# Hybrid encoder trunk: the forget gate's prefix low-rank columns ride in the keys' moving operand

## The edit

The 16 low-rank columns join the keys' weights: `wk_hi` and `wk_lo` hold two halves of 256 + 8 columns for every slice, and every key product becomes two of 264 columns into two banks. The 112 separate low-rank products are gone. The low-rank result now lies with tokens on partitions, so VectorE copies it into `lr_tok` (high, low and high parts), TensorE transposes it, and ScalarE copies it to `lrt_parts`. Three pairs of banks stand where four single banks were, so a block waits for the decayed keys of the block three before it. The low-rank weights are loaded on ScalarE's queue and scaled ahead of the first product; the first block's low rank and decay steps are one slot earlier, the own tokens' low-rank product one slot later.

```diff
-FORGET = [1, 2] + [2 * n - 1 for n in range(2, PRE)]
+FORGET = [0, 2] + [2 * n - 1 for n in range(2, PRE)]
-K_BANK = (0, 1, 5, 6)
-LR_BANK = (2, 7)
+KH, KC = KW // 2, (KW + RANK) // 2
+K_PAIRS = ((5, 6), (0, 1), (2, 3))
+LOGITS_BANK, OWN_LOGITS_BANKS = 7, (7, 3)
...
-            wk_hi, wk_lo = sb("wk_hi", [P, KT, KW], f32r, ph), sb("wk_lo", [P, KT, KW], f32r, ph)
+            wk_hi, wk_lo = sb("wk_hi", [P, KT, 2, KC], f32r, ph), sb("wk_lo", [P, KT, 2, KC], f32r, ph)
...
                 for k in ks:
                     kk = h * HK + k
-                    for j, (xt, wt) in enumerate(((hi, wk_hi), (hi, wk_lo), (lo, wk_hi))):
-                        ins = pe.matmul(bank[K_BANK[n % 4]][:, :], xt[slot][:, k], wt[:, kk], start=kk == 0 and j == 0, stop=kk == KT - 1 and j == 2)
+                    for x_lo, w_lo in sides:
+                        for c, b in enumerate(K_PAIRS[n % 3]):
+                            ins = pe.matmul(bank[b][:, 0:KC], (hi, lo)[x_lo][slot][:, k], (wk_hi, wk_lo)[w_lo][:, kk, c],
+                                            start=kk == 0 and (x_lo, w_lo) == (0, 0), stop=kk == KT - 1 and (x_lo, w_lo) == sides[-1])
                 return ins
...
-            def low_rank_of(n, h):
-                ...
-                    ins = pe.matmul(out, lr_pre[:, kk], parts[slot][:, :, k], start=kk == 0, stop=kk == KT - 1)
+            def low_rank_turned(n):
+                pe.wait_ge(s_lrtlo, n + 1)
...
+                pe.transpose(bank[K_PAIRS[n % 3][0]][0:6 * RANK, TURNED_AT:TURNED_AT + P], lr_tok[:], ident[:]).then_inc(s_lrturn, 1)
...
                         if (n, j) == (0, 0):
+                            pe.wait_ge(s_lrhi, 1)
                             pe.wait_ge(s_hi, ITEM["wk", 0] + 1)
+                            keys_of(0, 0, range(2), ((0, 0), (1, 0)))
+                            pe.wait_ge(s_lrlo, 1)
                             wait_item(pe, ITEM["wk", 0])
+                            keys_of(0, 0, range(2), ((0, 1),))
...
                 if h == 0:
-                    ge(pe, s_kdec, n - 3)
+                    ge(pe, s_kdec, n - 2)
...
                 keys_of(n, h, range(2))
+                if s == 1:
+                    low_rank_turned(0)
                 side(s - 1)
-                keys_of(n, h, range(2, HK))
+                keys_of(n, h, range(2, 6))
+                if s == 1:
+                    squares_of(1)
+                    forget_product(0)
+                turned(s)
+                keys_of(n, h, range(6, HK)).then_inc(s_used, 1)
...
             act.dma_start(norm[:], norms).then_inc(s_norm, 16)
+            act.dma_start(lr_raw[:], w_lr).then_inc(s_lrw, 16)
...
             def low_rank_taken(n):
                 lr_done(dve, n)
                 dve.wait_ge(s_ssq, n + 1)
-                dve.tensor_reduce(lrt[:, n % 2], bank[LR_BANK[n % 2]][0:2 * RANK, 0:2 * P].rearrange("p (a t) -> p t a", a=2), AX.X, ALU.add).then_inc(s_lrsum, 1)
...
-                dve.tensor_copy(lrt_parts[0:2 * RANK, n % 2], lrt[:, n % 2]).then_inc(s_lrthi, 1)
...
+                dve.tensor_copy(turn(0).bitcast(f32r), products).then_inc(s_lrthi, 1)
+                dve.tensor_copy(turn(2).bitcast(f32r), products)
...
                 dve.wait_ge(s_lrthi, n + 1)
-                dve.tensor_tensor(lrt_parts[2 * RANK:4 * RANK, n % 2], lrt[:, n % 2], lrt_parts[0:2 * RANK, n % 2].bitcast(f32), ALU.subtract).then_inc(s_lrtp, 1)
+                dve.tensor_tensor(turn(1).bitcast(f32r), products, turn(0), ALU.subtract).then_inc(s_lrtlo, 1)
```

More of the change, by code:

```diff
@@ L108, in pair_bank @@
     return 2 * (1 - p % 2)
[L112 removed]
+FORGET = [0, 2] + [2 * n - 1 for n in range(2, PRE)]
 DECAY = [f + 1 for f in FORGET[:-1]] + [FORGET[-1] + 2]
[L115 to L116 removed]
+KH, KC = KW // 2, (KW + RANK) // 2
+K_PAIRS = ((5, 6), (0, 1), (2, 3))
+LOGITS_BANK, OWN_LOGITS_BANKS = 7, (7, 3)
+TURNED_AT, SQUARES_COL, WINDOW_SQUARES_COL = KC, KC, (KC + P, 0)
 WINDOW_AT = (2, AT["outer"] + 3)
@@ L120 @@
 SQUARES_AT, MEANS_AT, ROOTS_AT, U_AT = (3, 4), (4, 5), (4, 6), (5, 7)
-ROOT_BANK, ROOT_COL = (5, 6), (8, 0)
+ROOT_BANK, ROOT_COL = (6, 6), (KC + 8, 0)
 GLA_AT = AT["q"] + 1
@@ L202, in build_trunk @@
             v_t = sb("v_t", [P, 2, OWN], f32, ph)
-        lr_pre, lr_own = sb("lr_pre", [P, KT, 2 * RANK], f32r), sb("lr_own", [P, KT, 2 * RANK], f32r)
+        lr_own = sb("lr_own", [P, KT, 2 * RANK], f32r)
+        win_sum, lr_tok = sb("win_sum", [P, OTH]), sb("lr_tok", [P, 6 * RANK])
         norm, bg, bg_half = sb("norm", [P, 2, KT]), sb("bg", [P, N_GATE]), sb("bg_half", [P, N_GATE])
@@ L214, in build_trunk @@
         lrt_own, lrt_tmp = sb("lrt_own", [2 * RANK, OWN]), sb("lrt_tmp", [2 * RANK, OWN])
-        win_sum, root_diag = sb("win_sum", [P, OTH]), sb("root_diag", [P, 2, OTH // 2])
+        root_diag = sb("root_diag", [P, 2, OTH // 2])
         root_mean, root = sb("root_mean", [P, 2]), sb("root", [P, 2])
@@ L245, in build_trunk @@
             la, edec, kdec = (sb(n, [P, KW], f32, ph) for n in ("la", "edec", "kdec"))
-            lrt, lrt_parts = sb("lrt", [2 * RANK, 2, P], f32, ph), sb("lrt_parts", [6 * RANK, 2, P], f32r, ph)
+            lrt_parts = sb("lrt_parts", [6 * RANK, 2, P], f32r, ph)
         with ExitStack() as ph:
@@ L313, in build_trunk, with key_banks @@
             sb("big_end", [P, 16], f32, big)
-        sb("wk_place", [P, 2 * KT * KW])
+        sb("wk_place", [P, 2 * KT * 2 * KC])
         banks = ctx.enter_context(nc.psum_tensor("banks", [P, 8, 512], f32))
         bank = [banks[:, i] for i in range(8)]
+        def key_banks(n):
+            a, b = K_PAIRS[n % 3]
+            return banks[:, a:b + 1]
         s_raw = [sem(f"raw{i}_loaded") for i in range(NRAW + NWIDE + NEARLY)]
@@ L336, in build_trunk @@
         s_lhi = sem("forget_log_hi_done")
-        s_lrthi, s_lrtop = sem("prefix_lr_hi_done"), sem("prefix_lr_hi_doubled")
-        s_lrsum = sem("prefix_lr_halves_added")
+        s_lrthi, s_lrtlo, s_lrturn = sem("prefix_lr_hi_done"), sem("prefix_lr_lo_done"), sem("prefix_lr_turned")
         s_lparts, s_lrtp = sem("forget_log_parts_done"), sem("prefix_lr_parts_done")
@@ L499, in _, with keys_of @@
         def _(pe):
-            def keys_of(n, h, ks):
+            def keys_of(n, h, ks, sides=((0, 0), (0, 1), (1, 0))):
                 slot = HL[ITEM["x", n, h]] % NHL
@@ L520, in squares_of @@
                 for h in range(2):
-                    ins = pe.matmul(bank[LR_BANK[n % 2]][:, 2 * P:2 * P + 2], red[:, n % 2, h], ones[:, 0:2], start=h == 0, stop=h == 1)
+                    ins = pe.matmul(bank[K_PAIRS[n % 3][1]][:, SQUARES_COL:SQUARES_COL + 2], red[:, n % 2, h], ones[:, 0:2], start=h == 0, stop=h == 1)
                 ins.then_inc(s_ssq, 1)
+            def low_rank_turned(n):
+                pe.wait_ge(s_lrtlo, n + 1)
+                if n == 0:
+                    pe.wait_ge(s_const, 16 * N_CONST)
+                pe.transpose(bank[K_PAIRS[n % 3][0]][0:6 * RANK, TURNED_AT:TURNED_AT + P], lr_tok[:], ident[:]).then_inc(s_lrturn, 1)
             def start():
@@ L529, in start @@
                         if (n, j) == (0, 0):
+                            pe.wait_ge(s_lrhi, 1)
                             pe.wait_ge(s_hi, ITEM["wk", 0] + 1)
-                            for k in range(2):
-                                for q, xt in enumerate((hi, lo)):
-                                    pe.matmul(bank[K_BANK[0]][:, :], xt[0][:, k], wk_hi[:, k], start=k == 0 and q == 0, stop=False)
+                            keys_of(0, 0, range(2), ((0, 0), (1, 0)))
+                            pe.wait_ge(s_lrlo, 1)
                             wait_item(pe, ITEM["wk", 0])
-                            for k in range(2):
-                                pe.matmul(bank[K_BANK[0]][:, :], hi[0][:, k], wk_lo[:, k], start=False, stop=False)
+                            keys_of(0, 0, range(2), ((0, 1),))
                             continue
@@ L539, in start @@
                             wait_item(pe, ITEM["wk", j])
[L540 to L545, removed]
+                        ins = keys_of(n, j // 4, [2 * j % HK, 2 * j % HK + 1])
+                        if j % 4 == 3:
+                            ins.then_inc(s_used, 1)
                 pe.wait_ge(s_set, 2)
@@ L556, in prefix, with turned @@
                 keys_of(n, h, range(2))
+                if s == 1:
+                    low_rank_turned(0)
                 side(s - 1)
-                keys_of(n, h, range(2, HK))
-                if (n, h) == (2, 0):
+                keys_of(n, h, range(2, 6))
+                if s == 1:
                     squares_of(1)
-                if h == 0:
-                    pe.wait_ge(s_lrt, n - 1)
-                low_rank_of(n, h).then_inc(s_used, 1)
+                    forget_product(0)
+                turned(s)
+                keys_of(n, h, range(6, HK)).then_inc(s_used, 1)
                 if h == 1:
                     squares_of(n)
+            def turned(s):
+                for n in range(1, PRE):
```

(103 more changed lines are left out.)

9 lines of the change are left out of this document (1 added, 8 removed).

## The computation

```python
def trunk_layer(h, ...):                                  # D_MODEL = 2048
    u = rms_norm(h, norm_pre)
    qa, ka, va, za, qg, kg, vg, zg, lr, ga, gg = split_cols(u @ w_in)   # kg: 512 columns, lr: 16
    ...
    log_a = log_sigmoid(lr @ w_forget_up + b_forget) / 16               # (tokens, 512)
    og, new_state = gla_mix(qg, kg, vg, log_a, state)
    ...
# gla_block, what a block leaves in the state:
b = cumsum(log_a); b_end = b[-1]
s1 = exp(b_end) * s0 + (kg * exp(b_end - b)).T @ vg
```

## Where the time went without the edit

| what | value |
| --- | --- |
| time, median of 3 runs | 664.27 us |
| span of the profiled execution, slowest core | 661.9 us |
| the 8 cores in that execution | 655.5 to 661.9 us |
| TensorE matmul busy | 625.3 us (94%), 5261 matmuls |
| VectorE busy | 526.4 us (80%) |
| ScalarE busy | 421.7 us (64%) |
| GpSimd busy | 227.9 us (34%) |
| HBM read, written | 137.93 MB, 2.82 MB |
| L506, keys of a block, 128x512 | 330 matmuls in the records |
| L515, low rank of a block, 128x256 | 112 matmuls |

### One profiled run, no edit

One profiled execution on the slowest core, in us unless ns is written; L12 is line 12 of the kernel. 1 busy time (PEld: TensorE's weight loads), 2 busy tenths in 40 slices (PEclk: granted clock), 3 DMA queues, 4 the chain that ended last, 5 costly groups with the idle time before them and its releaser, 6 DMA issues.

```text
span 661.9 us, 13638 instructions; the slowest of 8 cores (655.5 to 661.9 us)
## 1 busy us (share of the span) xinstructions
PE 625.3 (94%) x5261; PEld 526.5 (80%) x5261; DVE 526.4 (80%) x807; ACT 421.7 (64%) x748; POOL 227.9 (34%) x196
## 2 busy tenths in 40 slices
PE   3999999899899999999999999999999999999994
PEld 2787787654444899999889997888888999898894
DVE  4899888855667348545999989999999987998896
ACT  6735656686456445445553468779787876776882
POOL 0024222105000123000344369989889620000353
PEclk9999999999999999999999999999999999999998
DMA  8951222526334567655753699878899997989992
GB/s 245 301 171 43 87 56 82 158 84 231 112 89 125 169 183 242 218 179 160 257 189 129 194 298 305 257 255 258 289 311 297 284 337 250 334 290 325 336 356 75
DMA packets 44320, 141.64 MB, mean 214 GB/s; under 512 B 5164, under 2 KB 10156, under 8 KB 44128
## 3 DMA queue, kind: packets, MB, share of 16 engines
q1 hardware_dynamic: 44112, 140.75, 66.0%
q10 hardware_dynamic: 144, 0.02, 0.0%
HBM read 137.93 MB, written 2.82 MB: 213 GB/s over the span
## 4 chain that ended last, share of the span: by engine, by line
PE 27%; POOL 18%; issue 15%; DVE 12%; DMA 6%; ACT 4%; DVEq 0%; POOLq 0%; SPq 0%; ACTq 0%
PE banks L602 8%; PE banks L688 7%; POOL s L1754 6%; POOL bias L1753 6%; DVE low L1261 6%; DMA raw<-in_w_tiles 5%; PE banks L612 3%; PE banks L653 2%; ACT parts L1006 2%; POOL o_sq L1708 2%; PE banks L647 2%; DVE qe L1502 1%; DMA raw<-in_x_slab 1%; PE banks L696 1%; POOL o_sum L1714 1%
## 5 line engine op out<-in xcount | busy, mean ns | idle before, releaser
L1261 DVE TENSOR_TENSOR low<-raw,parts 128x1024 bf16<-128x1024 f32 (+1 forms) x226 | 281.1, 1266 | 67.5 <-ACT parts L1006 65.6
L1006 ACT ACTIVATE parts<-raw 128x1024 fp32r<-128x1024 f32 (+1 forms) x240 | 248.8, 1047 | 112.8 <-PE banks L612 32.8
L602 PE MATMUL banks<-u_own,parts 128*128 128x272 f32 x1216 | 175.0, 295 | 2.7 <-DVE za L1395 0.9
L602 PEld LDWEIGHTS banks<-u_own,parts 128*128 128x128 f32 x1216 | 158.1, 189 | 15.2 <-DVE gate L1395 6.0
L612 PE MATMUL banks<-u_b,low 128*128 128x136 bf16 x1216 | 89.3, 224 | 2.7 <-DVE low L1261 2.6
L612 PEld LDWEIGHTS banks<-u_b,low 128*128 128x128 bf16 x1216 | 72.6, 98 | 9.2 <-DVE low L1261 4.1
L506 PE MATMUL banks<-wk_hi,parts 128*128 128x512 f32 x220 | 74.1, 401 | 0.1
L688 PE MATMUL banks<-kd_hi,parts 128*128 128x512 f32 x112 | 64.4, 575 | 3.2 <-DVE ku L1384 2.5
L506 PEld LDWEIGHTS banks<-wk_hi,parts 128*128 128x128 f32 x220 | 41.7, 189 | 10.5 <-DVE wk_lo L1255 0.8
L1754 POOL COPY s<-nsink 68x1 f32<-68x1 f32 x32 | 48.2, 1506 | 0.5
L1679 POOL TENSOR_SCALAR gate<-gate 128x136 f32<-128x136 f32 x32 | 36.4, 1140 | 30.1 <-ACT gate L1141 29.6
(11 more groups left out here) (245 smaller groups left out, 1020.0 us busy)
## 6 DMA issues: line engine op xcount, KB each, us to landing
raw<-in_w_tiles SPq DMA_DIRECT2D x216, 512.0 KB, 5.3
raw<-in_x_pre SPq DMA_DIRECT2D x14, 512.0 KB, 5.4
raw<-in_x_slab SPq DMA_DIRECT2D x16, 448.0 KB, 3.8
raw<-in_w_gk SPq DMA_DIRECT2D x8, 512.0 KB, 10.7
xu_oth<-in_x_oth SPq DMA_DIRECT2D x1, 1472.0 KB, 11.4
xu_own<-in_x_own SPq DMA_DIRECT2D x1, 1088.0 KB, 10.4
x_res<-in_x_own SPq DMA_DIRECT2D x1, 1088.0 KB, 10.9
out_y<-o_out SPq DMA_DIRECT2D x3, 272.0 KB, 2.1
```

Of the source, the lines that this page charges most:

```text
L602: ins = pe.matmul(out[:, 0:2 * OWN], hi[slot][:, k], flat(ut[:, h * HK + k]), start=first and k == 0, stop=False)
L1006: act.activation(flat(hi[slot][:])[:, 0:n], raw[RAW_AT[i]][:, 0:n], ACT.Copy).then_inc(s_hi, 1)
L1261: dve.tensor_tensor(flat(low_place)[:, 0:n], raw[RAW_AT[i]][:, 0:n], flat(hi[slot][:])[:, 0:n].bitcast(f32), ALU.subtract).then_inc(s_lo, 1)
```

## A guess before measuring

TensorE was taken as the limit over the seven blocks of earlier tokens: 12.6 us leave, 3.5 and 1.4 us are added, 7.7 us saved. About 1.5 us given back leaves about 6 us: 658.5 us, range 655 to 663.

## On the chip

The kernel now needs 1.5% more time.

The time after is 1.0148 times the time before (95% interval 1.0123 to 1.0173): with 664.5 us before, about 674 us, where 658.5 us was forecast. Two other runs of the new kernel, in which the cores of a die were held to a lower clock, are left out. The profiled execution took 673.0 us, its span is 671.2 us on core 2; that of before was 661.9 us on core 3.

A forecast was written before the change was run, and what follows sets the result against it.

The forecast's parts named there:

- TensorE sets the pace, so work taken off it shows there: Seven blocks of earlier tokens: TensorE, busy for all of 60 to 100 us, is the limit until VectorE becomes it.
- Two products of 264 columns take 0.122 us each: Key products: 672 at 0.122 us replace 336 at 0.233 us, 3.5 us more on TensorE.
- The saving on TensorE: Seven blocks of earlier tokens: 12.6 us of low-rank products leave, 3.5 and 1.4 us are added; 7.7 us saved.
- the 0.2 us for one of the seven new transposes: Turning the low-rank columns on TensorE: seven new fp32 transposes, estimated at 0.2 us each, 1.4 us.
- A low-rank product of 256 columns: Separate low-rank products on TensorE: 112 leave, at 0.11 us each, 12.6 us.
- The start and the extra hop give back about 1.5 us together: First product waits for scaled low-rank columns, last block's forget logits gain a hop: together about 1.5 us lost.
- the forecast of 6 us: Whole kernel: about 6 us of gain left after the start stage gives some of TensorE's saving back.
- VectorE loses small work, so it stays below TensorE's new pace: Per block VectorE loses one reduce and two small copies, gains three copies of 32 columns, staying a little below TensorE's pace.
- Three blocks in flight bring short waits, if any: A block waits for decayed keys of the block three before; they come some us before TensorE needs them.
- The forecast's way to a slower kernel, 668 us: VectorE becomes the limit, bank waits cost five blocks about 2 us each, start 1 us late; chance of slower 0.11.
- What follows moves forward whole: After the blocks of earlier tokens: a pipeline behind the same TensorE moves forward whole, leaving about 6 us.

## Afterwards

### Why the prediction was wrong

**Main cause.** The time went up because two short instructions stand ahead of urgent work in in-order queues, and each waits for a TensorE product that comes late. ScalarE copies the turned low-rank columns of the next block ahead of the decay exponential of this one; VectorE takes the last block's low rank ahead of the forget logits of block 5. With both moved behind that work, and every product, bank and hop of the change kept (called the moved kernel below), the kernel took 662.8 us, 0.993 times the 667.5 us of the kernel before in the same series, instead of 1.0148 times. The move of ScalarE's copy alone gave 0.9985, that of VectorE's step alone 1.0079.

**"TensorE sets the pace, so work taken off it shows there": right for the kernel before, and only as long as the others stay ahead of it.** Before, TensorE was busy for all of 60 to 100 us. After, it had fewer busy microseconds, 622.1 for 625.3, and the span was 9.3 us longer, since TensorE waited 4.69 us for the own tokens' x at block 6 and 6.13 us for the last logarithm part (1.88 us before), and up to 2.69 us in earlier places.

**"Two products of 264 columns take 0.122 us each": right.** They start 0.122 us apart (36 of them in 4.40 us), as against 0.233 us for one of 512, with a full weight load for each. The saving on TensorE was forecast at 7.7 us, 1.1 us a block; in the moved kernel a block's period on TensorE was 13.72 us for 14.95 us before, a gain of 1.2 us where no wait falls into it. The sum holds small slips. No row stood behind the 0.2 us for one of the seven new transposes, and in the kernel after one moves the start of what follows by 0.10 us. A low-rank product of 256 columns, taken as 0.11 us, was 0.116 us (16 start in 1.86 us). With these, 13.0 - 3.7 - 0.7 = 8.6 us. The figures of the forecast as printed (0.11, 0.122, 0.233) give 7.2 us; the 7.7 us come of unrounded ones.

**"The start and the extra hop give back about 1.5 us together": the step that failed.** The forecast counted the hop (VectorE, TensorE, ScalarE) only in the last block's forget logits, within those 1.5 us. Its durations are small: copies of 0.16 us, a turn whose record is 0.27 us, a copy of 0.27 us. What it costs is the place in the queue, in every block. The old instruction in ScalarE's queue at this place waited for VectorE, 9.0 us in seven places up to 135 us; the new one waits for a turn that TensorE makes six slices into the next slot, 28.0 us in seven places. VectorE's idle time ahead of the decayed keys grew from 3.0 to 16.2 us, and the wait came back to TensorE. With ScalarE's copy moved behind the urgent work, that idle time was 2.1 us and the kernel took 0.9985 times the time before instead of 1.0148 times.

The start alone took about what was given to both: the first product began at 11.48 us instead of 10.22 us on the slowest cores, 1.3 us later, and 2.0 us later in the mean of the eight cores, VectorE having waited until 9.23 us for the low-rank weights. Even the moved kernel gave back more than 1.5 us: 1.3 us at the start, 1.28 us before block 6, 0.4 us more ahead of the last logarithm part (2.27 for 1.88 us), and 1.93 us for the last block's copied low rank, 4.9 us in all. So its net gain, 0.7% or 4.7 us of 664.5 us (interval 3.5 to 5.8 us), stays a little below the forecast of 6 us; the estimate of 8.6 us saved less these 4.9 us is 3.7 us.

**"VectorE loses small work, so it stays below TensorE's new pace": the busy time was right, the conclusion not.** VectorE had 521.1 us busy for 526.4 us, and in the moved kernel 18.07 of 20 us while TensorE was full. (The new copies are of 16 columns, not of 32 as forecast.) What counted was when it worked: the change also moved its low-rank step for the last block one slot earlier, and the forecast gave that no price: a second failed step. That move alone, made in the kernel before, cost 0.49% (3.3 us): VectorE stood still for 6.14 us and TensorE for 6.59 us instead of 1.88 us.

**"Three blocks in flight bring short waits, if any": right.** The same restriction put into the kernel before from block 4 on gave 1.0002, and TensorE had no wait for decayed keys in the kernel after. The forecast's way to a slower kernel, 668 us, went by that wait and by a VectorE too busy; the loss came with a VectorE less busy than before.

**"What follows moves forward whole": it moved as a whole, but backward.** The outer products of the prefix began at 147.7 us instead of 138.6 us, 9.2 us later, and the span grew by 9.3 us, so a loss made in the prefix did reach the end whole. In the moved kernel they began at 135.1 us. How much of that gain reached the end isn't shown by its profile, whose span is 661.4 us: it is of the later series, in which the kernel before itself ran 3 us longer.

**The clock made it worse.** In the kernel after TensorE stood idle from about 100.3 to 105.0 us; by windows of 2 us its granted clock was 0.93 from 101 to 103 us and 0.50 from 103 to 109 us (columns: stretch and its length, busy us of TensorE, its weight loads, VectorE, ScalarE and GpSimd, then the granted clock, DMA share and GB/s):

```profile
101.00:103.00 2.00, 0.00 (x0) 0.00 (x0) 2.00 (x4) 0.22 (x1) 0.00 (x0) 0.93 0.00 0
103.00:105.00 2.00, 0.00 (x0) 0.01 (x1) 2.00 (x9) 1.76 (x4) 0.00 (x0) 0.50 0.77 250
105.00:107.00 2.00, 1.98 (x9) 2.00 (x10) 1.93 (x4) 2.00 (x3) 0.00 (x0) 0.50 0.03 12
107.00:109.00 2.00, 2.00 (x7) 1.27 (x7) 2.00 (x6) 1.38 (x3) 0.14 (x1) 0.50 0.00 0
```

Some 4 us of work were done at 1.2 GHz (0.50) instead of 2.4 GHz (1.00): four products of 264 columns start in 0.88 us there, 0.22 us each, for 0.122 us. So a wait of 4.7 us cost about 2 us more, by my estimate from these rows. The two other waits of that kernel have the same behind them: after 2.69 us the clock was 0.54 from 65 to 67 us, after 6.13 us it was 0.50 from 128 to 132 us. After the 1.88 us of the kernel before it was 1.00 from 118 to 120 us. From 100 to 140 us the mean is 0.83, where it was 1.00 and 0.91 before.

**The order in ScalarE's queue.** In the kernel after the exponential started at 92.66 us, right behind the copy that had waited 4.85 us, and 3.5 us after its own input was done. The Trainium skill says, in "PSUM — Partial Sum Buffer", section "Engine vs sequencer instructions", that the queues of ScalarE, VectorE and GpSimd are strictly first in, first out. The trace agrees for this pair: the exponential did not pass the copy.

### What to carry to other kernels

When a change reroutes a value through one more engine, don't add only the durations of the hop: for each engine on the way, look at what stands behind the new instruction in its queue, and compare when its input comes with when that work is needed. Here an instruction that waits for the pacing engine did best behind the work of its step that the pacing engine itself would wait for (0.993 for 1.0148). The same place can be wrong for one block: in the last one TensorE then waited 1.93 us for the moved copy; a different order for that block alone was not tried. The sign of such a coupling was a busy share that fell on TensorE, VectorE and ScalarE at once, and the list of waits named the place.

### What the runs showed that I had not expected

The place of one copy of 0.27 us per block was worth about 1.6% of the whole kernel (0.9985 times the time before with the copy moved, 1.0148 times with it where it was). It delayed unrelated work too, the own tokens' x, which stood further back in VectorE's queue: TensorE's wait for it fell from 4.69 to 1.28 us when the copy was moved. And a wait of TensorE in the middle of the kernel cost nearly half as much again in the clock, by estimate: idle for 4.7 us, then about 4 us at half the rate.
